# State-space blocks in four column groups and two batches, inputs placed by identity products

**Profiler page.** The page is one execution under the profiler, slowest core; times in us unless marked ns, Lnnn a source line. Parts: engine busy times, 40 slices in busy tenths (PEclk is TensorE's granted clock), DMA queues, the critical chain, the costliest instruction groups (busy, mean ns, idle before and its releaser), DMA issues.

```text
span 1137.2 us, 18593 instructions
## 1 busy us (share of the span) xinstructions
PE 1101.2 (97%) x7478; PEld 1005.6 (88%) x7478; DVE 799.1 (70%) x939; ACT 595.6 (52%) x816; POOL 274.6 (24%) x282
## 2 busy tenths in 40 slices
PE   6899999988899999999999999999999999999997
PEld 6899999988899888888998888888988888888897
DVE  6799876788586777666687776665454576766676
ACT  6644444353326555555566555554556665555453
POOL 7799998940001100000220000011011110000021
PEclk9999999988899999999999999999999999999998
DMA  8465553331135565656555656565422356556552
GB/s 210 145 197 176 185 171 122 111 130 57 37 94 182 163 202 178 193 180 194 183 177 177 198 173 197 179 194 188 148 93 93 121 174 197 186 185 194 191 188 76
DMA packets 179706, 183.06 MB, mean 161 GB/s; under 512 B 16168, under 2 KB 173488, under 8 KB 179632
## 3 DMA queue, kind: packets, MB, share of 16 engines
q1 hardware_dynamic: 179488, 181.99, 51.2%
q10 hardware_dynamic: 144, 0.04, 0.0%
HBM read 180.95 MB, written 1.05 MB: 160 GB/s over the span
## 4 chain that ended last, share of the span: by engine, by line
PE 70%; DVE 4%; ACT 2%; issue 1%; POOL 0%; POOLq 0%; DVEq 0%; ACTq 0%
PE acc L1758 32%; PE acc L1760 16%; PE bank L1463 3%; PE bank L1465 2%; PE bank L1464 2%; DVE w_lo L969 2%; PE acc L1463 2%; PE acc L1465 2%; PE acc L1464 2%; PE acc L1591 1%; PE acc L1698 1%; PE acc L1684 1%; PE misc L1591 1%; ACT w_hi L637 1%; PE acc L1674 1%
## 5 line engine op out<-in xcount | busy, mean ns | idle before, releaser
L969 DVE TENSOR_TENSOR w_lo<-raw,w_hi 128x1024 fp32r<-128x1024 f32 x346 | 458.3, 1336 | 194.9 <-ACT w_hi L637 192.6
L637 ACT ACTIVATE w_hi<-raw 128x1024 fp32r<-128x1024 f32 x346 | 356.7, 1040 | 244.1 <-PE acc L1760 86.9
L1758 PE MATMUL acc<-op_both,w_hi 128*128 128x512 f32 x1056 | 372.6, 397 | 0.9 <-DVE op_both L982 0.6
L1760 PE MATMUL acc<-op_both,w_lo 128*128 128x256 f32 x1056 | 296.3, 281 | 0.0
L1758 PEld LDWEIGHTS acc<-op_both,w_hi 128*128 128x128 f32 x1056 | 198.2, 188 | 49.4 <-issue 1.4
L1760 PEld LDWEIGHTS acc<-op_both,w_lo 128*128 128x128 f32 x1056 | 199.7, 189 | 0.0
L1758 PE MATMUL acc<-g_all,w_hi 128*128 128x512 f32 x528 | 183.2, 392 | 0.0
L1463 PE MATMUL bank<-op_both,w_hi 128*128 128x256 f32 x576 | 169.8, 295 | 8.1 <-DVE op_both L982 4.4
L1464 PE MATMUL bank<-op_both,w_lo 128*128 128x256 f32 x576 | 165.2, 287 | 0.0
L1465 PE MATMUL bank<-op_both,w_hi 128*128 128x256 f32 x576 | 165.0, 286 | 0.0
L464 POOL TENSOR_TENSOR square_sum<-squares 128x512 f32<-128x512 f32 x9 | 12.7, 1406 | 608.8 <-issue 607.9
(11 more groups left out here) (319 smaller groups left out, 1698.4 us busy)
## 6 DMA issues: line engine op xcount, KB each, us to landing
raw<-in_ffn_w_dram SPq DMA_DIRECT2D x258, 512.0 KB, 4.0
raw<-in_sb_w_qkv_dram SPq DMA_DIRECT2D x24, 512.0 KB, 3.5
raw<-in_s_w_glu_dram SPq DMA_DIRECT2D x16, 512.0 KB, 3.5
raw<-in_ple_gate_dram SPq DMA_DIRECT2D x16, 512.0 KB, 3.5
raw<-in_s_w_in_dram SPq DMA_DIRECT2D x8, 512.0 KB, 3.4
raw<-in_sb_w_o_dram SPq DMA_DIRECT2D x8, 512.0 KB, 3.3
raw<-in_ffn_w_dram SPq DMA_DIRECT2D x12, 256.0 KB, 3.1
raw<-in_ple_proj_dram SPq DMA_DIRECT2D x4, 512.0 KB, 3.4
```

Source lines behind the costliest of these rows:

```text
L637: act.activation(w_hi[:, slot, 0:width], raw[:, slot, 0:width], ACT.Copy).then_inc(hi_done, 1)
L969: dve.tensor_tensor(w_lo[:, slot, 0:width], raw[:, slot, 0:width], w_hi[:, slot, 0:width].bitcast(F32), ALU.subtract).then_inc(lo_done, 1)
L1758: pe.matmul(pairs[h][:, m].rearrange("p i t -> p (i t)"), wh, x.rearrange("p i t -> p (i t)"), start=first, stop=False, skip_group_check=True)
L1760: return pe.matmul(pairs[h][:, m, 0, :], wl, x[:, 0, :], start=False, stop=last, skip_group_check=True)
```

**Timings so far.**

- time, median of 3 runs: 1140.76 us (1136.09 to 1142.25)
- profiled execution: 1139.01 us, its span 1137.2 us
- mean granted TensorE clock: 0.985
- busy share of the span: PE 97%, DVE 70%, ACT 52%, POOL 24%
- first feed-forward stage ends, state-space layer begins: 239.9 us
- state-space layer ends: about 370 us

**Computes.**

```python
def s5_mixer(h, w_in, a_re, a_im, log_dt, b_re, b_im, c_re, c_im, d_skip, w_glu):
    u = h @ w_in
    ug = u.reshape(bsz, seq_len, S5_GROUPS, S5_GROUP)
    ...
    bu_re = jnp.einsum('blgh,gph->blgp', ug, bbar_re)
    bu_im = jnp.einsum('blgh,gph->blgp', ug, bbar_im)
    ...
    _, _, s_re, s_im = lax.associative_scan(
        _s5_combine, (a_seq_re, a_seq_im, bu_re, bu_im), axis=1)
    y = (jnp.einsum('blgp,ghp->blgh', s_re, c_re)
         - jnp.einsum('blgp,ghp->blgh', s_im, c_im))
    y = y.reshape(bsz, seq_len, D_MODEL) + d_skip * u
    z = jax.nn.gelu(y)
    z_out, z_gate = jnp.split(z @ w_glu, 2, axis=-1)
    return z_out * jax.nn.sigmoid(z_gate)
```

**Change tried.** The within-step blocks are made in two batches of 16 instead of eight of four. In a batch the four products of a step go to four column groups of 32 of the array, and to four partition groups of the result; the skip term is laid out to match, and each batch adds it in one operation. DVE then takes one copy of each block row group and ACT three (before two and two). The inputs of a state-space group were placed by sixteen copies of 32 x 128, eight on DVE and eight on ACT; now sixteen products with slices of the identity (`spread`) put them into the bank that has just been read, and ACT takes the bank in one copy. The tables that order the layer's work are new. The parameters of the skip term are loaded in another layout, and a few waits are moved, not shown here.

```diff
+        skip = sb("skip", [P, NQ // 4, 2 * H], at=spot["p_rows"])
 
...
-        BETWEEN = {(3, 2): [("in", 0, 0)], (3, 3): [("in", 0, 1)],
-                   (4, 1): [("step", 0)], (4, 3): [("in", 1, 0)],
+        BETWEEN = {(3, 0): [("spread", 0)], (3, 2): [("in", 0, 0)], (3, 3): [("in", 0, 1)],
+                   (4, 1): [("spread", 1), ("step", 0)], (4, 3): [("in", 1, 0)],
                    (5, 1): [("in", 1, 1)], (5, 3): [("out", 0, 0)],
-                   (6, 1): [("out", 0, 1)], (6, 3): [("turn", 0), ("step", 1)],
-                   (7, 1): [("in", 2, 0), ("in", 2, 1)],
-                   (7, 3): [("out", 1, 0), ("out", 1, 1), ("step", 2), ("in", 3, 0), ("in", 3, 1), ("turn", 1)],
+                   (6, 1): [("spread", 2), ("out", 0, 1)], (6, 3): [("in", 2, 0), ("in", 2, 1), ("turn", 0)],
+                   (7, 1): [("step", 1)],
+                   (7, 3): [("out", 1, 0), ("out", 1, 1), ("spread", 3), ("step", 2), ("turn", 1), ("in", 3, 0), ("in", 3, 1)],
                    (9, 1): [("out", 2, 0)], (9, 3): [("out", 2, 1)],
                    (10, 1): [("turn", 2), ("step", 3)],
-                   (11, 1): [("out", 3, 0)], (11, 3): [("out", 3, 1)],
-                   (12, 1): [("turn", 3)]}
-
-
-        DVE_WORK = {1: [("mean",)], 2: [("row",), ("place", 0)], 3: [("place", 1), ("back", 0), ("scan", 0)],
-                    5: [("back", 1), ("place", 2), ("scan", 1)], 6: [("low", 0)],
-                    7: [("place", 3), ("back", 2), ("low", 1), ("scan", 2)], 8: [("back", 3)], 9: [("scan", 3)],
-                    10: [("low", 2)], 12: [("low", 3)]}
-        ACT_WORK = {2: [("place", 0)], 3: [("place", 1)], 5: [("place", 2)], 6: [("gelu", 0), ("high", 0)],
-                    7: [("place", 3), ("gelu", 1), ("high", 1)], 10: [("gelu", 2), ("high", 2)], 12: [("gelu", 3), ("high", 3)]}
+                   (12, 3): [("out", 3, 0)], (13, 1): [("out", 3, 1)],
+                   (13, 3): [("turn", 3)]}
+
+
+        DVE_WORK = {1: [("mean",)], 2: [("row",), ("place", 0)], 3: [("place", 1), ("back", 0)], 4: [("scan", 0)],
+                    5: [("place", 2), ("back", 1)], 6: [("scan", 1)],
+                    7: [("place", 3), ("low", 0), ("back", 2), ("low", 1), ("scan", 2)], 8: [("back", 3)], 9: [("scan", 3)],
+                    10: [("low", 2)], 13: [("low", 3)]}
+        ACT_WORK = {2: [("place", 0)], 4: [("place", 1)], 6: [("place", 2), ("gelu", 0), ("high", 0)],
+                    7: [("gelu", 1), ("place", 3), ("high", 1)], 10: [("gelu", 2), ("high", 2)], 13: [("gelu", 3), ("high", 3)]}
 
         def x_bank(g):
 
...
-            return (i // 2, i % 2) if 0 <= i < NQ // 2 else (None, None)
+            return i if 0 <= i < NQ // 2 else None
+
+        def block_rows(b, c):
+
+            return within[b].rearrange("p (i c) x -> p i c x", c=4)[:, :, c, :]
 
         def operand(u, k):
...
-                                        small[0:32, 3, :].unsqueeze(2).broadcast_to([32, NQ, 32]), ALU.mult))
+                for quad in range(4):
+                    r = slice(32 * quad, 32 * quad + 32)
+                    link(pool.tensor_tensor(skip[r], ident[r, r].unsqueeze(1).broadcast_to([32, KD, 32]),
+                                            small[r, 3, 0:KD].unsqueeze(2).broadcast_to([32, KD, 32]), ALU.mult))
 
             def s5_parameters():
...
-                if i is None or second:
+                s = block_at(c)
+                if s is None or s % 2:
                     return
+                i = s // 2
                 act.wait_ge(block_first, i + 1)
-                o = within[i // 4][:, 4 * (i % 4):4 * (i % 4) + 4, :]
-                for quad in (2, 3):
+                o = block_rows(i // 4, i % 4)
+                for quad in (1, 2, 3):
                     r = slice(32 * quad, 32 * quad + 32)
                     act.activation(o[r, :, 32 * quad:P], o[0:32, :, 0:P - 32 * quad], ACT.Copy).then_inc(block_taken, 1)
...
 
                 def place(j):
 
-                    act.wait_ge(u_scaled, j + 1)
-                    for quad in (2, 3):
-                        for tau in range(TAU):
-                            src = scaled_u[32 * quad:32 * quad + 32, :, :, tau]
-                            dst = u_steps[32 * tau:32 * tau + 32, 8 * j:8 * j + 8, :]
-                            dst = dst.rearrange("p (k j) c -> p k j c", k=2)[:, :, quad, :]
-                            act.activation(dst, src, ACT.Copy).then_inc(u_placed, 1)
+                    act.wait_ge(u_turned, j + 1)
+                    act.activation(u_steps[:, 8 * j:8 * j + 8, :].rearrange("p q c -> p (q c)"),
+                                   bank[j % 2].rearrange("p a t -> p (a t)"), ACT.Copy).then_inc(u_placed, 1)
 
                 def gelu(g):
 
...
-                i, second = block_at(c)
-                if i is None:
+                s = block_at(c)
+                if s is None:
                     return
-                if second:
+                i = s // 2
+                if s % 2:
                     dve.wait_ge(turned_done, 2 * i + 2)
                     dve.tensor_copy(w_in_state[:, 1, 4 * i:4 * i + 4].rearrange("p q t e h -> p (q t e h)"), stat[:, :])\
                         .then_inc(turned_taken, 1)
                     return
-                o = within[i // 4][:, 4 * (i % 4):4 * (i % 4) + 4, :]
-                kk = misc.rearrange("p (q c) -> p q c", q=4)
-                dve.wait_ge(block_done, i + 1)
-                dve.tensor_tensor(kk[0:32, :, 0:32], kk[0:32, :, 0:32], skip[:, 4 * i:4 * i + 4, :], ALU.add)\
-                    .then_inc(block_skip, 1)
-                dve.wait_ge(block_skip, i + 1)
-                dve.tensor_copy(o[0:32], kk[0:32]).then_inc(block_first, 1)
-                dve.tensor_copy(o[32:64, :, 32:P], kk[0:32, :, 0:P - 32]).then_inc(block_taken, 2)
+                b, c = i // 4, i % 4
+                kk = misc.rearrange("p (i x) -> p i x", i=4)
+                if c == 0:
+                    dve.wait_ge(block_done, b + 1)
+                    dve.tensor_tensor(kk[:, :, 0:32], kk[:, :, 0:32], skip[:, 4 * b:4 * b + 4, :], ALU.add)\
+                        .then_inc(block_skip, 1)
+                    dve.wait_ge(block_skip, b + 1)
+                dve.tensor_copy(block_rows(b, c)[0:32], kk[32 * c:32 * c + 32]).then_inc(block_first, 1)
 
             def s5(st, nxt):
                 n0, zu, v, u = st.n0, st.u + 1, nxt.v, nxt.u
-                scaled_u = scratch[:, 1, :].rearrange("p (k c t) -> p k c t", k=2, t=TAU)
 
                 def place(j):
                     dve.wait_ge(pe_done, n0 + 2 * j + 2)
                     if j:
-                        dve.wait_ge(u_placed, 16 * j)
+                        dve.wait_ge(u_turned, j)
                     dve.tensor_tensor(scratch[:, 1, :].rearrange("p (k t) -> p k t", k=2), bank[j % 2][:, :, :], r_bc, ALU.mult)\
                         .then_inc(u_scaled, 1)
-                    dve.wait_ge(u_scaled, j + 1)
-                    for quad in (0, 1):
-                        for tau in range(TAU):
-                            src = scaled_u[32 * quad:32 * quad + 32, :, :, tau]
-                            dst = u_steps[32 * tau:32 * tau + 32, 8 * j:8 * j + 8, :]
-                            dst = dst.rearrange("p (k j) c -> p k j c", k=2)[:, :, quad, :]
-                            dve.tensor_copy(dst, src).then_inc(u_placed, 1)
                 A, B, C, E = (t.rearrange("p a t -> p (a t)") for t in (a_n, b_n, silu, prod))
                 s_re, s_im = (squares[:, i].rearrange("p a t -> p (a t)") for i in range(2))
 
...
                     return
-                if i == 0:
-                    pe.wait_ge(state_first, 4)
-                if i % 4 == 0:
-                    pe.wait_ge(weights_ready, i // 4 + 1)
-                if not second:
-                    pe.wait_ge(block_taken, 4 * i)
-                    pe.wait_ge(turned_taken, 2 * i)
-                    for q in range(4):
+                i, second = s // 2, s % 2
+                if s % 8 == 0:
+                    b = s // 8
+                    if b == 0:
+                        pe.wait_ge(state_first, 4)
+                    pe.wait_ge(weights_ready, b + 1)
+                    if b:
+                        pe.wait_ge(block_first, 4 * b)
+                    for k in range(4):
                         for part in range(2):
-                            lhs = w_in_state[:, part, 4 * i + q, TAU - 1, :, :].rearrange("p e h -> p (e h)")
-                            rhs = w_state_out[:, part, 4 * i + q, 0:TAU].rearrange("p t e h -> p (t e h)")
-                            mm = pe.matmul(misc[0:32, P * q:P * q + P], lhs, rhs, start=part == 0, stop=part == 1)
+                            for quad in range(4):
+                                q = 16 * b + 4 * k + quad
+                                lhs = w_in_state[:, part, q, TAU - 1, :, :].rearrange("p e h -> p (e h)")
```

(79 more changed lines are left out.)

**Outcome.** The kernel needs nearly the same time, 0.44% less.

| | before | after |
|---|---|---|
| time, median of 8 runs each | 1140.05 us | 1134.08 us |
| ratio, with its 95% interval | | 0.9956 (0.9936 to 0.9976) |
| span of the profiled execution | 1137.2 us | 1130.2 us |
| first feed-forward stage ends | 239.9 us | 244.3 us |
| state-space layer ends | 370.3 us | 365.6 us |

By the ratio the kernel became faster by about 5 us (the medians lie 6.0 apart), not by 16. The layer is some 9 us shorter. The stage ahead of it, where the blocks are made, ends more than 4 us later, although its products became cheaper.

A forecast was written before the change was run, and what follows sets the result against it. The prediction took TensorE to bound the kernel where the change acts. Its terms, -11.3 - 14 + 4 + 5, came to about -16 us: 1124.5 us, expected between 1116 and 1133.

The forecast's parts named there:

- Sixty-four block products fall from 15.3 to about 4 us: 11.3 saved.: First feed-forward stage, TensorE: block products rotating over four column groups cost about 4 us instead of 15.3, saving 11.3.
- The layer's idle time ... should mostly go: State-space layer: TensorE's waits on the scalar engine, 1.69 us before the first state product and 4.76 before the first turn, mostly vanish.
- together about 14: State-space layer: the idle time plus the time lost to low clock after two waits, about 14 us saved.
- Four spreads ... about 1 us each: 4.: State-space layer, TensorE: four new spreads of sixteen products, about 1 us each at full clock, add 4 us.
- GpSimd's term: Layer's column sum: TensorE waits for GpSimd's squares until about 241.2, some 3 us idle and 2 at low clock, adding 5.

**Why the prediction was wrong.**

The forecast was 1124.5 us, 16 less than before; it came out about 5 less. The direction was right and the size was not.

- **"Sixty-four block products fall from 15.3 to about 4 us: 11.3 saved."** The products did fall, to two batches of 1.96 us. The step failed at "saved": it took TensorE's time for the time of the stage. Each pair of weight chunks also holds a chain on the other engines: the high part of a chunk on the scalar engine, its low part and a row of blocks on the vector engine, block copies on the scalar engine, and only then the copy of the transposes that TensorE needs. It takes about 5 us from the end of a chunk. With 1.9 us of block products beside it TensorE needed slightly longer than that, and without them it needs 3.3 us and waits: 1.5 to 3.8 us in each of six rounds, and not at all in the two rounds that still hold a batch of block products. **This is the main cause of the small gain:** in that stage the waits at the transposes grew from 1.9 to 13.5 us, and these, with an estimated 5 us more lost to a low clock, took back the 11.4 us saved and 4 more. The stage's idle time rose by 10.4 us and its clock loss by 5.1; less 11.4 that makes +4.1, and the stage became 3.9 us longer.
- Copying the transposes ahead of the block copies, with nothing else changed, took away every wait for the scalar engine and ended the stage at 235.8 us instead of 244.3 (239.9 before the change); the kernel took 1128.3 us, beside 1137.9 for the kernel before. The part of the change in the layer alone, without the blocks, took 1132.0 us beside the same 1137.9, no worse than the whole change's 1134.1 beside 1140.1.
- The chain had also become longer, as a third block copy of 0.43 us had gone to the scalar engine. With that copy back on the vector engine 10.3 of the 13.5 us of waits were left, so it is the smaller part of the cause; the kernel took 1127.8 us all the same, as the stage's clock was 0.98 instead of 0.92, and why it was is open.
- With the order mended the vector engine was the next to be late. Its splits (the low parts of the chunks) took 2.2 to 2.9 us there, beside GpSimd's products of 128 x 1024, and 1.23 in the changed kernel with GpSimd idle. With these products left out as well they took 1.22, the stage ended at 229.0 us and the kernel took 1121.0, beside 1139.6 before. That the stage's end is so near the 228.6 that subtracting 11.3 us gives is in part chance: the kernel before had a wait of 1.9 us behind a split of 2.93 us beside the same products, and what it would gain without them was not run. What is shown is that the order alone brought 4 us of the saving to the stage's end, and that the rest needed a free vector engine. The Trainium skill's page "SBUF — State Buffer", section "Who interferes with whom", states that a vector instruction with two inputs in SBUF contends with a GpSimd instruction that reads SBUF; a split has two such inputs, and the run without the wide products agrees (1.22 us in place of 2.2 to 2.9).
- **"The layer's idle time ... should mostly go", "together about 14".** Right in kind and larger than said: 8.6 us less idle time and an estimated 10.4 us less lost to the clock, as the clock was 1.00 through the whole layer, up from 0.92.
- **"Four spreads ... about 1 us each: 4."** Mis-sized: 2.03 us each, 8.1 in all. A spread is the sixteen products that place the inputs; its price was taken from the turn, the sixteen that bring the outputs back, which read neighbouring numbers and write every fourth; the spread reads every fourth. Reading neighbours instead, in a single run, it took 1.08 us, as the turn does at full clock, and the layer was 3.9 us shorter. With this the layer gained 9.1 us where the forecast had 10 before GpSimd's term. That the two are so close is chance: 5 us more than forecast came back from idle time and clock, 4 more went into the spreads, and some 2 us of TensorE's work in the layer stay unexplained, which may lie in the estimate of the clock loss.
- **"And GpSimd ... some 3 us idle and 2 more at the low clock."** Not there: the column sum came at 252.0 us, not 241.2, and GpSimd had been idle for 6.9 us, as the stage ended after its tables. What the term would cost with a stage that ends near 228.5 and all tables made was not run. With the transposes first the stage ended at 235.8, GpSimd went from its tables to the squares without a pause, and the column sum came 11.1 us after the stage's end instead of 7.7; TensorE did not wait at it. Cutting 3 us from GpSimd's queue there changed no more than the noise (1127.3 against 1128.3 us). GpSimd mattered mainly in the other way, by stretching the vector engine's work.

Put together: -16.3 forecast, +15.2 for the stage (3.9 longer where 11.3 shorter was said), +0.9 for the layer, and -5 for the GpSimd term that didn't come: -5.2 for stage and layer. The stage began 0.5 us later, which makes the -4.7 at the layer's end in the two traces. Their spans differ by 7.0 us; where the other 2 come from is not shown.

**What to carry to other kernels.**

TensorE busy at 97% does not mean that a saving on it reaches the end: look for the chain on the other engines that its longest operations cover, and compare its length with what is left of TensorE's work in the same round. In a queue that runs in order, put the copy that the busiest engine waits for ahead of those that nothing waits for yet. Take the price of a product from a row with the same read step, not only the same shape.

**What the runs showed of the hardware.**

- Sixteen products of 32 columns with 128 rows streamed took 1.08 us when they read neighbouring 32-bit numbers and 2.03 us when they read every fourth, at the same full clock. The Trainium skill's page "Advanced Engine Details and Errata", section "SBUF Cachelines", wants at least two hits on a line of 16 bytes; every fourth number is a new line each time, and the two runs agree. Its section "PSUM Cachelines" says that any non-contiguous pattern there slows products significantly: the turn writes every fourth number and took the same 1.08 us for sixteen, so this case differs, and the measurement decides.
- The same vector split took 1.23 us with GpSimd idle, 1.65 to 3.41 us beside GpSimd's 128 x 1024 products, and 1.22 us at the same place without them.
- The clock did not follow the idle time evenly. With one block copy moved back 12 us of idle time were left in the stage at a mean clock of 0.98; with the whole change 13.7 us came with 0.92.
